# A mixture-of-experts kernel: each expert's gate and up weights requested and awaited in two halves

### What does this kernel compute?

```python
def moe_ffn(x, w_router, router_bias, w_e_gate, w_e_up, w_e_down, w_s_gate, w_s_up, w_s_down):
    ...
    gates = jnp.zeros((T, N_EXPERTS), jnp.float32).at[jnp.arange(T)[:, None], e_idx].set(w)
    ...
    def expert(acc, xs):
        wg, wu, wd, g = xs
        h = jax.nn.silu(t @ wg) * (t @ wu)
        return acc + g[:, None] * (h @ wd), None
    routed, _ = lax.scan(expert, jnp.zeros_like(t), (w_e_gate, w_e_up, w_e_down, gates.T))
    shared = (jax.nn.silu(t @ w_s_gate) * (t @ w_s_up)) @ w_s_down
    return (routed + shared).reshape(B, S, D)
```

### What was edited?

Each gate and up load of 1 MB becomes two of 512 KB, one for each half of the contraction steps: gate's and up's first halves go first, then the second halves. A slot has a semaphore for each half. PE waits for the first halves before k = 0 and for the second halves before k = 4. The slots, the bytes, the matmuls and when a slot may be reloaded stay as they are; the down weights are still one load.

```diff
-        W_GU = [sem(f"ld_gu{s}") for s in range(len(SLOT_AT))]
+        W_GU = [[sem(f"ld_gu{s}{q}") for q in range(2)] for s in range(len(SLOT_AT))]
...
             def load_gate_up(e, s):
-                sp.dma_start(w_gu[s][:, 0], gate_w[bass.ds(e, 1)].rearrange("e (p k) f -> (e p) k f", k=KD)).then_inc(W_GU[s], 16)
-                sp.dma_start(w_gu[s][:, 1], up_w[bass.ds(e, 1)].rearrange("e (p k) f -> (e p) k f", k=KD)).then_inc(W_GU[s], 16)
+                for q in range(2):
+                    ks = slice(q * KD // 2, (q + 1) * KD // 2)
+                    sp.dma_start(w_gu[s][:, 0, ks], gate_w[bass.ds(e, 1)].rearrange("e (p k) f -> (e p) k f", k=KD)[:, ks])\
+                        .then_inc(W_GU[s][q], 16)
+                    sp.dma_start(w_gu[s][:, 1, ks], up_w[bass.ds(e, 1)].rearrange("e (p k) f -> (e p) k f", k=KD)[:, ks])\
+                        .then_inc(W_GU[s][q], 16)
...
-                pe.wait_ge(W_GU[own_slot(r)], (uses_before(r, n) + 1) * 32)
-                pe.wait_ge(W_GU[tail_slot(r)], (n + 1) * 32)
                 for k in range(KD):
+                    if k % (KD // 2) == 0:
+                        pe.wait_ge(W_GU[own_slot(r)][2 * k // KD], (uses_before(r, n) + 1) * 32)
+                        pe.wait_ge(W_GU[tail_slot(r)][2 * k // KD], (n + 1) * 32)
                     for c in range(4):
                         w = w_gu[own_slot(r) if c < 3 else tail_slot(r)]
```

More of the change, by code:

```diff
@@ L388, in _ @@
                 if j == 3:
-                    sp.dma_start(w_gu[0][:, 0], gate_w[0].rearrange("(p k) f -> p k f", k=KD)).then_inc(W_GU[0], 16)
-                    sp.dma_start(w_gu[0][:, 1], up_w[0].rearrange("(p k) f -> p k f", k=KD)).then_inc(W_GU[0], 16)
+                    for q in range(2):
+                        ks = slice(q * KD // 2, (q + 1) * KD // 2)
+                        sp.dma_start(w_gu[0][:, 0, ks], gate_w[0].rearrange("(p k) f -> p k f", k=KD)[:, ks])\
+                            .then_inc(W_GU[0][q], 16)
+                        sp.dma_start(w_gu[0][:, 1, ks], up_w[0].rearrange("(p k) f -> p k f", k=KD)[:, ks])\
+                            .then_inc(W_GU[0][q], 16)
                     sp.dma_start(w_dn[0], down_w[0].rearrange("(p k) n -> p k n", k=2)).then_inc(W_DN[0], 16)
```

### What did one profiled run look like?

How to read it: one execution, slowest core, us unless ns; L and a number is a source line. 1 busy time by engine, 2 the same in 40 slices (tenths; PEclk the granted TensorE clock), 3 DMA queues, 4 the chain that set the end, 5 groups by cost and what they waited for, 6 DMA issues and landing times.

```text
span 1054.4 us, 17237 instructions
## 1 busy us (share of the span) xinstructions
PE 935.2 (89%) x6706; PEld 417.4 (40%) x6706; DVE 387.0 (37%) x932; ACT 231.4 (22%) x460; POOL 165.5 (16%) x163
## 2 busy tenths in 40 slices
PE   7999897989999989999999999989989989999000
PEld 4444486754456443333333333333333333333000
DVE  1159897354455632112221221221111111211598
ACT  1325411353323012111211111211111111111010
POOL 3000601010000111111121111121111111111451
PEclk9999998989999999999999999999999989999655
DMA  8022212026007628999999999999999999983791
GB/s 283 1 92 108 80 45 115 1 80 250 0 1 277 263 78 324 413 395 407 412 402 418 397 400 389 384 403 393 364 412 379 365 418 360 376 351 133 320 370 40
DMA packets 59800, 281.99 MB, mean 267 GB/s; under 512 B 9808, under 2 KB 20304, under 8 KB 32752
## 3 DMA queue, kind: packets, MB, share of 16 engines
q1 hardware_dynamic: 45648, 247.76, 59.3%
q0 software_dynamic: 14112, 33.68, 8.3%
HBM read 268.82 MB, written 29.36 MB: 283 GB/s over the span
## 4 chain that ended last, share of the span: by engine, by line
PE 67%; DVE 15%; DMA 14%; issue 1%; ACT 1%; SPq 1%; POOL 0%; DVEq 0%; POOLq 0%; ACTq 0%
PE ps L1583 26%; PE ps L1606 12%; DMA arena<-in_w_e_up 12%; PE ps L1454 5%; PE ps L1287 5%; DVE arena L1252 5%; PE ps L1571 3%; DVE arena L928 3%; PE ps L1515 3%; DVE top L926 3%; PE ps L1372 2%; PE ps L1508 1%; PE ps L1424 1%; PE ps L1444 1%; PE ps L1503 1%
## 5 line engine op out<-in xcount | busy, mean ns | idle before, releaser
L1583 PE MATMUL ps<-arena 128*32 128x512 f32 x3072 | 347.5, 605 | 12.8 <-DMA arena<-in_w_e_up 12.8
L613 ACT ACTIVATE arena<-ps 128x512 f32<-128x512 f32 (+6 forms) x255 | 137.1, 575 | 309.6 <-PE ps L1606 148.7
L1583 PEld LDWEIGHTS ps<-arena 128*32 128x32 f32 x3072 | 96.3, 111 | 222.4 <-issue 207.6
L1606 PE MATMUL ps<-arena 128*32 128x512 f32 x1536 | 173.6, 592 | 0.6 <-ACT arena L613 0.6
L1191 DVE SCALAR_TENSOR_TENSOR arena<-ps,slot_v,arena 128x256 f32<-128x256 f32 x48 | 23.3, 485 | 322.5 <-ACT arena L814 322.5
L569 POOL DMA_INDIRECT y_rows<-arena,idx_s x48 | 48.2, 1004 | 475.1 <-DVE arena L1198 464.0
L1606 PEld LDWEIGHTS ps<-arena 128*32 128x32 f32 x1536 | 49.7, 110 | 115.2 <-issue 114.4
L814 ACT ACTIVATE arena<-ps 128x256 f32<-128x256 f32 x48 | 18.5, 385 | 315.8 <-PE ps L1583 315.8
L1287 PE MATMUL ps<-arena 128*128 128x512 f32 x176 | 78.9, 605 | 5.9 <-ACT arena L682 4.0
L1198 DVE COPY arena<-ps 128x512 f32<-128x512 f32 x48 | 33.2, 692 | 124.0 <-PE ps L1606 124.0
L1571 PEld LDWEIGHTS ps<-ident,arena 128*128 128x128 f32 x384 | 46.5, 194 | 41.5 <-issue 39.9
(11 more groups left out here) (242 smaller groups left out, 732.1 us busy)
## 6 DMA issues: line engine op xcount, KB each, us to landing
arena<-in_w_e_gate SPq DMA_DIRECT2D x64, 1024.0 KB, 9.8
arena<-in_w_e_up SPq DMA_DIRECT2D x64, 1024.0 KB, 20.7
arena<-in_w_e_down SPq DMA_DIRECT2D x64, 1024.0 KB, 21.1
arena<-y_rows SPq DMA_DIRECT2D x16, 1024.0 KB, 12.1
arena<-in_w_in SPq DMA_DIRECT2D x8, 1024.0 KB, 5.5
arena<-in_w_out SPq DMA_DIRECT2D x2, 2048.0 KB, 9.5
arena<-in_x SPq DMA_DIRECT2D x4, 512.0 KB, 4.8
arena<-in_x SPq DMA_DIRECT2D x1, 2048.0 KB, 7.9
```

Of the source, the lines that this page charges most:

```text
L613: return a.activation(o, i, ACT.Copy)
L1583: last = m(ps[c * QUAD:(c + 1) * QUAD, 2 + i2(r), :], xgT[:, i2(r), k * P + c * QUAD:k * P + (c + 1) * QUAD], w[:, :, k], start=k == 0, st ...
L1606: last = m(ps[c * QUAD:(c + 1) * QUAD, 5 + half, :], heT_x[:, i2(r), k * P + c * QUAD:k * P + (c + 1) * QUAD], w[:, k, half * 512:(half + ...
```

### What were the times without the change?

| | |
|---|---|
| median of 3 runs | 1065.32 us |
| the profiled execution, its span | 1056.15 us, 1054.4 us |
| PE busy | 935.2 us (89%) |
| DMA bytes, mean rate | 281.99 MB, 267 GB/s |
| slices from 448 to 606 us: GB/s | 407 412 402 418 397 400 |
| slices from 606 to 922 us: GB/s | 389 384 403 393 364 412 379 365 418 360 376 351 |
| gate load, 1024 KB each, x64 | median 9.8 us from issue to landing |
| up load, 1024 KB each, x64 | median 20.7 us from issue to landing |
| down load, 1024 KB each, x64 | median 21.1 us from issue to landing |

### What was predicted before the run?

Full DMA engines carrying the weights were taken to set the pace from about 610 us. Terms -3.5 (end), -3 (idle filled), +2.5 (packets) gave -4, said as -5 us: 1060.0 us, from 1049 to 1067 us.

### Faster or slower?

New time over old: 1.0058, so slower.

With the change the kernel took 1069.51 us (median of 8 runs, 1067.8 to 1073.35), the kernel before 1064.23 us (8 runs, 1060.63 to 1066.34). The ratio is 1.0058, 95% interval 1.0041 to 1.0074: slower, where faster was forecast.

What follows compares the result with a forecast made beforehand.

Steps and rivals of the forecast that it cites:

- The stage is paced by full DMA engines from about 610 us on: Experts' stage: weights set the pace, a body of six taking 75.8 us against 71.0 us at full clock; engines are full.
- At the last wait PE has k = 0 to 3 behind it when the second halves land, and ends 3.5 us after them, so 3.5 us are won: End of the experts' stage: the last round ends 3.5 us after its second halves land, not 7.07; sure gain 3.5 us.
- Earlier requests fill what the engines had idle, 3 us gained: From 610 us on: buffers free earlier, filling 1 to 3% idle of 330 us, 3 to 8 us, of which 3 taken.
- Smaller packets cost 5 ns each, 2.5 us where it counts: Weight loads: 16,384 more packets at about 5 ns over 16 engines, 5 us over all bodies, about half where it counts.
- The engines are full and halves carry the same bytes, so that only packets are priced: Weight loads: full engines carry the same bytes in halves, so the change can't give back all of some 20 us.
- SyncE's further issues hide behind the queue: Weight load requests: SyncE's extra issues hide behind a queue some 25 us deep; no cost was put on them.
- somewhat more: PE's clock: fewer waits may keep it up, so the sum of -4 was said as -5 us.
- The strongest way to the other side: Half-size transfers run full engines 2% slower, 6.5 us over 330 us, against 3.5 won: 1068 us; slower had 0.17.

### Why was the prediction wrong?

The main cause: the change cuts each gate and up load along the contraction, and this made transfers less efficient on DMA engines that were already full, by more than PE's earlier start gave back. With the cut loads kept and one wait for all of a slot, the kernel took 1076.57 us against 1063.47 us beside it, 13.1 us more; with the two waits of the change it took 1069.51 us, so the early start returned 7.1 us. The loss has two parts. Whole loads laid down in 4 KB pieces, so that only the packets shrink from 8 to 4 KB, took 1069.11 us, 5.6 us more. The other 7.5 us come from the source: a half load reads 4 KB out of every 8 KB of the weights. With halves that are contiguous rows, and still 4 KB packets and one wait, the kernel took 1068.22 us against 1062.42 beside it, a ratio of 1.0044 (1.0025 to 1.0062) where the halves with gaps had 1.0127 (1.0105 to 1.0149). The number of loads is not it: with 4 KB packets and each load cut into even and odd partitions, as many loads and packets as in the change, the kernel took 1068.98 us, ratio 1.0054.

- **The stage is paced by full DMA engines from about 610 us on: right.** The weights' transfers, not PE, set the time of a body of six rounds. From 450 to 930 us the engines' share went from 0.98 to 1.00 while the rate fell from 393 to 386 GB/s, and a body took 77.0 us from wait to wait instead of 75.8.
- **At the last wait PE has k = 0 to 3 behind it when the second halves land, and ends 3.5 us after them, so 3.5 us are won: right in kind.** All six waits for gate and up were for first halves at k = 0; PE never waited at k = 4. At the last one the second halves landed 4.0 us after the first, and the round's 64 matmuls ended 4.5 us after that, at 961.6 us: they took 8.47 us and not 7.00, as PE came out of a wait at a lower granted clock (0.83 from 953.1 to 961.6 us). In the profiles the stage of the experts took 599.8 us with the early start and 603.7 with one wait for everything, 3.9 us. The medians give it 7.1 us, and what lies beyond the 4 us stays open. With halves that are contiguous rows the medians give 2.6 us and the profiles nothing (595.6 against 595.5 us): not resolved.
- **Earlier requests fill what the engines had idle, 3 us gained: the step is not borne out.** The idle share did vanish (0.98 to 1.00), but it was filled by the same bytes taking longer; nothing was left as a gain. The room for it was also reckoned slightly wrong: 3% of 330 us is 10 us, not 8.
- **Smaller packets cost 5 ns each, 2.5 us where it counts: mis-sized.** That figure was a straight line through the mean packets of two queues, whose mixes of sizes differ. With the packets alone made smaller, engine time on the weights' queue rose by 241 us over 16,384 packets, 15 ns each (an estimated 10 ns if the kernel with loads cut into even and odd partitions is the base, whose engine time was 10,077 us and not 10,004), and the kernel by 5.6 us. The Trainium skill, "DMA: Bandwidth & Descriptors", section "Why small descriptors are slow (HBM only)", describes a fixed overhead that each packet carries and 32 bytes of metadata for each operation; the direction agrees, and the size here is 15 ns from 8 to 4 KB and 10 ns from 8 to 2 KB.
- **The engines are full and halves carry the same bytes, so that only packets are priced: the step that failed outright.** The gaps that each half leaves in its source were put at nothing, without a reason, and were the largest cost, 7.5 us. Why reads with gaps keep the engines busy longer no run here shows.
- **SyncE's further issues hide behind the queue: right as to the number of loads.** Loads cut into even and odd partitions (8 KB packets, twice as many loads) took 1060.94 us, ratio 0.9982; cut four ways, 1058.26 us. In the kernels with 4 KB packets SyncE is held in its issues (up to 5.7 us for one in the changed kernel), in those with 8 KB hardly (up to 1.4 us), and it is on 7% of the chain that ended last in the changed kernel, 1% before. Against it as the loss speaks that whole loads in 4 KB pieces lost 5.6 us with SyncE on only 1% of that chain, and that the engines were full, share 0.99 to 1.00, while it was held. That is argued, not tried by itself.

In sum the forecast was -3.5 - 3 + 2.5 = -4, said as -5 us. Measured parts: +5.6 for packets, +7.5 for gaps, -7.1 for the early start, together +6.0. That they add up is no check, as each is the difference of two neighbours on the way from 1063.47 to 1069.51 us; against the 1064.23 us beside it the change lost 5.3. The "somewhat more" for a clock kept up by fewer waits didn't come either: PE waited 19.8 us for up weights instead of 12.8. The strongest way to the other side, transfers 2% slower on full engines and 1068 us, is nearly what came in rate (1.8% less) and in time, but partly by luck: it set 6.5 us of loss against 3.5 won, where 13.1 stood against 7.1, and it spoke of the size of the transfers, where smaller packets alone cost 5.6.

### What carries over to other kernels?

Where the DMA engines are full, a finer cut of a load is paid in their time: look first at what it does to the size of a packet and to the gaps in the source, and weigh that against the wait that it shortens. If halves are wanted, choose the order of the contraction so that each half is contiguous in memory (1.0027 instead of 1.0058 here, with intervals that just touch); here even that was slower than not cutting at all. Cutting a load into every second or fourth partition, so that each packet keeps its 8 KB, was free.

### What did the runs show of the hardware?

- Loads over partitions 0 to 63 and 64 to 127 in turn ran at 206 GB/s with the engines' share at 1.02, the same bytes cut into even and odd partitions at 407 GB/s, and the kernel took 1510.54 against 1060.94 us. The Trainium skill, "SBUF — State Buffer", section "Door 1: The DMA port swizzle (why `[64,N]` ≈ `[32,N]`)", has 16 ports, of which partitions 0 to 63 reach one half and 64 to 127 the other, while even or odd partitions reach all; the two rates, one about half of the other, agree with that.
- Reading 4 KB out of every 8 KB was slower than reading without gaps, with the same number and size of packets: q1 engine time 10,438 against 10,233 us, 1076.57 against 1068.22 us (ratios 1.0127 and 1.0044 to the kernel before beside each).
- 384 further loads of 256 KB with 8 KB packets did not cost time; the kernel was 0.4% faster (0.9941 to 0.9985), with 10.3 us of PE waits instead of 12.8. I have no cause for that gain.
- An issue on SyncE did not take a fixed time: in the changed kernel 0.33 to 5.66 us for a gate load, median 0.84, where it was 0.33 to 0.45 before.
